# First block's norms, the order of its last products, and the expert routing, rewritten in a 256-token two-block kernel

### Which function is being tuned?

```python
x = x + m @ w_out                                   # first block, end of its mixer
h = rmsnorm(x, norm2_g)
u = causal_dwconv(h @ ffn_up, ffn_conv_w, ffn_conv_b)
x = x + (gelu(u_gate) * u_val) @ ffn_down           # end of the first block
x = rmsnorm(x, final_g)
for l in range(2):
    x = x + hybrid_mixer(rmsnorm(x, norm_mix[l]), ...)
    x = x + expert_choice_ffn(rmsnorm(x, norm_ffn[l]), ...)

def expert_choice_ffn(h, w_router, w_gate, w_up, w_down):
    aff = softmax(h @ w_router)                     # 256 x 16
    gate, idx = lax.top_k(swapaxes(aff, 1, 2), 32)  # 32 tokens for each of 16 experts
    xe = h[idx]
    ye = (silu(xe @ w_gate) * (xe @ w_up)) @ w_down
    return zeros_like(h).at[idx].add(gate * ye)
```

### What does the change do?

- Norm `first`: the identity and the parameters `pv` get a semaphore each; ScalarE's table load and TensorE's idle matmuls wait for the identity alone, those matmuls are 8 (issued ahead) and 2 instead of 24, and the product of two gains (`gain`) moves behind the scaled copies of VectorE.
- End of the first mixer: the last two pieces of the output projection are multiplied for tb 0 first and then for tb 1; the table load of Sqrt moves ahead of ScalarE's last splits, and VectorE's last split behind the norm.
- Norm `m0`: the last two pieces of the down projection are multiplied bank by bank; squares and weighted squares are in halves of 512 columns, behind each bank's addition.
- Routing, in both layers: one scaling with a broadcast instead of two, the turn of the affinities writes them in the order of the sequence, and the first max and match_replace read the bank, with no copy; three rounds of idle matmuls instead of four; the copy, turn and scaling of picked tokens are in halves, and the products take the even chunks first within each 4.

```diff
@@ -509,6 +509,8 @@
     def merged_low(l, n):
         return (dve_s if n == 3 else pool_s)["ml", l, n]
 
+    Q0, Q1, W0, B0 = (c_mx[:, 2 * i:2 * i + 2] for i in range(4))
+
     GAIN = {"first": "g1", "ffn": "g2", "m0": "gm0", "m1": "gm1"}
...
@@ -546,15 +548,19 @@
                 e.matmul(bk[b][:, 0:128], ident[:, :], ident[:, :], start=True, stop=True)
 
         def norm(tag):
-            if tag == "m0":
-                keep([(act_s, ("sq0", tag)), (dve_s, ("s2", tag, 0)), (dve_s, ("s2", tag, 1))], 4, 3)
+            if tag == "first":
+                P.wait_ge(*s_id["ident"])
+                for _ in range(8):
+                    e.matmul(bk[4][:, 0:128], ident[:, :], ident[:, :], start=True, stop=True)
+            elif tag == "m0":
+                keep([(act_s, ("sq", tag, 0, 1)), (dve_s, ("s2", tag, 1, 0))], 4, 3)
             elif tag == "m1":
                 warm(2, 6)
                 keep([(dve_s, ("sq", tag, 1)), (dve_s, ("rs", tag, 0))], 2, 3)
             else:
-                keep([(act_s, ("sq0", tag)), (dve_s, ("sq1", tag))], 4, 3)
-            if tag != "m1":
-                keep([(dve_s, ("rs", tag, 0)), (dve_s, ("rs", tag, 1))], 2, 3)
+                if tag == "ffn":
+                    keep([(dve_s, ("po", "f", 1, 0)), (dve_s, ("po", "f", 1, 1))], 4, 3)
+                keep([(dve_s, ("rs", tag, 0))], 2, 2)
             for c in range(8):
                 b = turned_at(tag, c)
                 if tag == "m1" and c == 5:
...
@@ -691,9 +697,28 @@
                 pair(p, b, npieces, k_per, rhs[bi])
                 reader[b] = [(dve_s, ("mg", l, g))]
 
+        def project_blocks(M, p):
+
+            for tb in range(2):
+                q = slice(tb * 128, (tb + 1) * 128)
+                for j in (2, 3):
+                    wh, wl = halves(p + 4 + j, 2, 512)
+                    P.wait_ge(*merged_low("f", j))
+                    for k in range(2):
+                        kk = 2 * j + k
+                        t = mm3(bk[6 + tb][:, :], M.h[:, kk, q], M.l[:, kk, q], wh[:, k, :], wl[:, k, :],
+                                start=False, stop=(kk == 7))
+                    if tb:
+                        t.then_inc(*pe_w.mark(p + 4 + j))
+                if tb == 0:
+                    t.then_inc(*pe_s.mark(("po", "f", 1)))
+                reader[6 + tb] = [(dve_s, ("po", "f", 1, tb))]
+
         def project(l, M, p):
             for i in range(2):
                 for j in range(4):
+                    if l == "f" and i == 1 and j == 2:
+                        return project_blocks(M, p)
                     wh, wl = halves(p + 4 * i + j, 2, 512)
                     P.wait_ge(*merged_low(l, j))
                     for tb in range(2):
...
             P.wait_ge(*dve_s["at", kk // 2])
-            for tb in range(2):
-                q = slice(tb * 128, (tb + 1) * 128)
-                for hf in range(2):
-                    b = 4 + 2 * tb + hf
-                    c = slice(hf * 512, (hf + 1) * 512)
-                    if kk == 0:
-                        bank_free(b)
-                    t = mm3(bk[b][:, :], AT.h[:, kk, q], AT.l[:, kk, q], wh[:, 0, c], wl[:, 0, c],
-                            start=(kk == 0), stop=(kk == 21))
-                    if kk == 21 and b < 7:
-                        t.then_inc(*pe_s.mark(("acc", "f", b)))
-            t.then_inc(*pe_w.mark(p))
+            return mm3(bk[b][:, :], AT.h[:, kk, q], AT.l[:, kk, q], wh[:, 0, c], wl[:, 0, c],
+                       start=(kk == 0), stop=(kk == 21))
+        for kk in range(20):
+            for b in range(4, 8):
+                if kk == 0:
+                    bank_free(b)
+                t = down(kk, b)
+            t.then_inc(*pe_w.mark(first["down", 0] + kk))
+        for b in range(4, 8):
+            t = down(20, b)
+            if b == 7:
+                t.then_inc(*pe_w.mark(first["down", 0] + 20))
+            t = down(21, b)
+            if b < 7:
...
@@ -1033,10 +1064,11 @@
             P.wait_ge(*dve_s["aff", l])
             bank_free(5)
             for tb in range(2):
-                t = e.transpose(bk[5][0:16, tb * 128:(tb + 1) * 128], L2[:, tb, :], ident[:, :])
+                t = e.matmul(bk[5][0:16, 0:256].rearrange("p (m a) -> p a m", a=4)[:, 2 * tb:2 * tb + 2, :], L2[:, tb, :],
+                             ident[:, :].rearrange("p (a m) -> p a m", a=2), start=True, stop=True, skip_group_check=True)
             t.then_inc(*pe_s.mark(("afft", l)))
-            reader[5] = [(dve_s, ("aft", l))]
-            keep([(dve_s, ("top", l, r)) for r in range(4)], 4, 0)
+            reader[5] = [(dve_s, ("out", l, 0))]
+            keep([(dve_s, ("top", l, r)) for r in range(3)], 4, 0)
             P.wait_ge(*dve_s["top", l, "all"])
             bank_free(6)
             for a in range(4):
...
@@ -1063,15 +1095,15 @@
                         t = e.matmul(bk[0][32 * j:32 * j + 32, 256:512], PO[:, 2 * (ex % 2) + tb, :],
                                      X[:, tb, 256 * j:256 * j + 256], start=(tb == 0), stop=(tb == 1), skip_group_check=True)
                 t.then_inc(*pe_s.mark(("gather", l, ex)))
-                reader[0] = [(dve_s, ("places", l, ex))]
+                reader[0] = [(dve_s, ("places", l, ex, 1))]
 
             def turn_tokens(ex):
-                P.wait_ge(*dve_s["places", l, ex])
-                bank_free(1)
                 for h in range(2):
+                    P.wait_ge(*dve_s["places", l, ex, h])
+                    bank_free(1)
                     t = e.transpose(bk[1][:, 256 + 128 * h:384 + 128 * h], TP[:, 128 * h:128 * h + 128], ident[:, :])
                 t.then_inc(*pe_s.mark(("places", l, ex)))
-                reader[1] = [(dve_s, ("xe", l, ex))]
+                reader[1] = [(dve_s, ("xe", l, ex, 1))]
 
             def expert_up(ex, kind, bank):
                 bank_free(bank)
@@ -1079,9 +1111,9 @@
                     for n, key, k0, nk in parts(kind, l, ex, i):
                         P.wait_ge(*s_slab[slot[n]][n])
                         w = slot_ap[slot[n]][:, 0:1024 * nk].rearrange("p (k n) -> p k n", k=nk)
-                        for k in range(nk):
+                        for k in (0, 2, 1, 3) if nk == 4 else (0, 1):
                             c = 4 * i + k0 + k
-                            P.wait_ge(*dve_s["xe", l, ex])
+                            P.wait_ge(*dve_s["xe", l, ex, c % 2])
                             for j in range(4):
                                 t = e.matmul(bk[bank][32 * j:32 * j + 32, 0:256], XE[:, c, :],
                                              w[:, k, 256 * j:256 * j + 256], start=(c == 0), stop=(c == 7))
...
@@ -1199,6 +1231,9 @@
             if tag == "m1":
                 V.wait_ge(*act_s["xn", tag, 0])
                 e.tensor_copy(X[:, 0, 0:512], bk[4][:, :]).then_inc(*dve_s.mark(("xc", 0, 0)))
+            if tag == "first":
+                V.wait_ge(*s_pv["pv"])
+                e.tensor_tensor(par("gm0", 0, 8), par("gm0", 0, 8), par("fgc", 0, 8), ALU.mult).then_inc(*dve_s.mark("gain"))
             for p in ahead[0:1]:
                 low(p)
...
@@ -1554,6 +1590,7 @@
         V.wait_ge(*dve_s["po", "f", 1, 1])
         square(flat(TMP[1]), X[:, 1, 512:1024], 0.0, c_ss[:, 3:4], ("sq1", "ffn"))
         norm("ffn")
+        split(first["wout", 0] + 7)
         reached("ffn", "DVE")
 
...
-        V.wait_ge(*dve_s["s1"])
-        e.tensor_scalar(c_ss[:, 6:8], c_ss[:, 0:2], 1e-6, 1e-12, ALU.mult, ALU.add).then_inc(*dve_s.mark(("s1", "m0")))
-        weighted_square(1)
+
+        def weighted_square(tb, h):
+            s, (to, init) = slice(512 * h, 512 * h + 512), ((W0, 1e-12), (c_ss[:, 4:6], 0.0))[h]
+            e.tensor_tensor_reduce(out=XSQ[:, tb, s], in0=XSQ[:, tb, s], in1=FG2[:, s], scale=1.0, scalar=init, op0=ALU.mult,
+                                   op1=ALU.add, accum_out=to[:, tb:tb + 1]).then_inc(*dve_s.mark(("s2", "m0", tb, h)))
+
+        def small_sum(tb, h):
+
+            to, q, w = ((B0, Q0, W0), (c_ss[:, 6:8], Q1, B0))[h]
+            V.wait_ge(*dve_s.now)
+            e.scalar_tensor_tensor(to[:, tb:tb + 1], q[:, tb:tb + 1], 1e-6, w[:, tb:tb + 1], ALU.mult,
+                                   ALU.add).then_inc(*dve_s.mark(("sb", tb, h)))
+
+        def first_weighted(b):
+            if b == 4:
+                V.wait_ge(*pool_s["fg2"])
+            elif b < 7:
+                V.wait_ge(*act_s["sq", "m0", 0, b - 5])
+                weighted_square(0, b - 5)
+                small_sum(0, b - 5)
+        add_banks("f", pe_w[N1 - 1], first_weighted)
+        V.wait_ge(*dve_s["ab", "f", 3])
+        V.wait_ge(*act_s["sq", "m0", 1, 0])
+        weighted_square(1, 0)
+        small_sum(1, 0)
+        V.wait_ge(*act_s["sq", "m0", 1, 1])
+        weighted_square(1, 1)
+        small_sum(1, 1)
+        V.wait_ge(*dve_s["sb", 0, 1])
+        e.tensor_tensor(c_ss[:, 0:2], Q0, Q1, ALU.add).then_inc(*dve_s.mark("s1"))
 
         def layer_max(l, i):
```

(79 more changed lines are left out.)

### What did one profiled run look like?

One profiled execution on the slowest core, in us unless ns is written; L12 is line 12 of the kernel. 1 busy time (PEld: TensorE's weight loads), 2 busy tenths in 40 slices (PEclk: granted clock), 3 DMA queues, 4 the chain that ended last, 5 costly groups with the idle time before them and its releaser, 6 DMA issues.

```text
span 1827.6 us, 34182 instructions
## 1 busy us (share of the span) xinstructions
PE 1548.2 (85%) x15384; PEld 1191.2 (65%) x15384; DVE 758.9 (42%) x1531; ACT 596.2 (33%) x1061; POOL 76.2 (4%) x85
## 2 busy tenths in 40 slices
PE   8999999999999999976666666999999866675665
PEld 8989998998899998543333232899996533332332
DVE  7886578887555665210110110546663111010111
ACT  5765546665455653000000000546641000000001
POOL 1020000000120001000000000001010000000000
PEclk9999999999999999988878888999999988878878
DMA  7434446544473568999999999944488999999997
GB/s 265 181 142 157 167 174 241 195 181 167 161 276 128 196 250 360 403 429 431 430 430 430 430 431 429 376 156 164 182 353 355 428 429 431 429 431 429 430 429 302
DMA packets 45681, 566.93 MB, mean 310 GB/s; under 512 B 6640, under 2 KB 7184, under 8 KB 10336
## 3 DMA queue, kind: packets, MB, share of 16 engines
q1 hardware_dynamic: 40176, 552.62, 73.9%
q0 software_dynamic: 3584, 11.51, 1.7%
q10 hardware_dynamic: 1776, 0.62, 0.1%
HBM read 563.66 MB, written 1.05 MB: 309 GB/s over the span
## 4 chain that ended last, share of the span: by engine, by line
PE 61%; DMA 33%; another core or an unknown queue 2%; DVE 2%; ACT 1%; issue 0%; DVEq 0%; ACTq 0%
DMA slab<-in_slabs 33%; PE bank L579 14%; PE bank L580 14%; PE bank L581 14%; PE bank L1086 5%; PE bank L1134 3%; PE bank L540 1%; PE bank L1152 1%; PE bank L911 1%; PE bank L970 1%; PE bank L934 1%; PE bank L1063 1%; PE bank L591 0%; PE bank L599 0%; PE bank L595 0%
## 5 line engine op out<-in xcount | busy, mean ns | idle before, releaser
L1086 PE MATMUL bank<-slab,xe 128*32 128x256 f32 x4096 | 310.8, 459 | 155.4 <-DMA slab<-in_slabs 155.0
L1174 DVE TENSOR_TENSOR wl<-slab,wh 128x1024 fp32r<-128x1024 f32 (+1 forms) x286 | 348.0, 1230 | 187.6 <-ACT wh L1811 187.3
L579 PE MATMUL bank<-hth,wh 128*128 128x256 f32 x1344 | 387.1, 288 | 0.1
L580 PE MATMUL bank<-htl,wh 128*128 128x256 f32 x1344 | 380.0, 283 | 0.0
L581 PE MATMUL bank<-hth,wl 128*128 128x256 f32 x1344 | 379.9, 283 | 0.0
L1811 ACT ACTIVATE wh<-slab 128x1024 fp32r<-128x1024 f32 (+1 forms) x286 | 296.2, 1047 | 165.9 <-PE bank L581 158.2
L1086 PEld LDWEIGHTS bank<-slab,xe 128*32 128x32 f32 x4096 | 143.5, 127 | 302.4 <-DMA slab<-in_slabs 196.5
L579 PEld LDWEIGHTS bank<-hth,wh 128*128 128x128 f32 x1344 | 257.3, 191 | 9.7 <-issue 7.5
L580 PEld LDWEIGHTS bank<-htl,wh 128*128 128x128 f32 x1344 | 257.5, 192 | 0.1
L581 PEld LDWEIGHTS bank<-hth,wl 128*128 128x128 f32 x1344 | 257.3, 191 | 0.0
L1134 PE MATMUL bank<-slab,ha 128*32 128x256 f32 x2048 | 144.1, 431 | 76.4 <-DMA slab<-in_slabs 75.0
(11 more groups left out here) (379 smaller groups left out, 2193.5 us busy)
## 6 DMA issues: line engine op xcount, KB each, us to landing
slab<-in_slabs SPq DMA_DIRECT2D x251, 2048.0 KB, 47.8
slab<-in_slabs SPq DMA_DIRECT2D x23, 1024.0 KB, 11.1
bias<-in_bias POOLq DMA_DIRECT2D x32, 192.0 KB, 3.5
bias<-in_bias POOLq DMA_DIRECT2D x8, 256.0 KB, 6.4
x<-in_x SPq DMA_DIRECT2D x2, 512.0 KB, 4.5
rg<-in_rg POOLq DMA_DIRECT2D x1, 1024.0 KB, 9.5
bt<-in_rel POOLq DMA_DIRECT2D x1, 768.0 KB, 11.5
fg<-in_final_g POOLq DMA_DIRECT2D x1, 512.0 KB, 3.8
```

What stands on the lines that cost most here:

```text
L579: e.matmul(o, wh, xh, start=start, stop=False, skip_group_check=True)
L580: e.matmul(o, wh, xl, start=False, stop=False, skip_group_check=True)
L1086: t = e.matmul(bk[bank][32 * j:32 * j + 32, 0:256], XE[:, c, :], w[:, k, 256 * j:256 * j + 256], start=(c == 0), stop=(c == 7))
L1174: e.tensor_tensor(lo, src, hi.bitcast(F32), ALU.subtract).then_inc(*dve_l.mark(p))
```

### How fast was the old version?

| what | value |
|---|---|
| time of the runs | 1830.0 us median |
| profiled execution, its own time | 1829.4 us |
| its span | 1827.6 us |
| PE, DVE, ACT busy | 85%, 42%, 33% |
| DMA, mean over the span | 310 GB/s |
| share of the chain that ended last | PE 61%, DMA 33%, DVE 2%, ACT 1% |

### What was predicted before the run?

TensorE was taken to bound the first block and both mixers, the DMA queue the experts. Start 2.3, norm ffn 0.4, norm m0 1.4 and routing 2.1 sum to 6.2 us saved: 1823.8 us, range 1820.5 to 1827.3.

### Faster or slower?

Run time stayed within half a per cent, down by 0.20%.

The changed kernel takes 1826.8 us (median of 20 runs, 1825.1 to 1833.14), the kernel before 1829.97 us (20 runs, 1828.55 to 1832.9). The ratio is 0.9980, with a 95% interval of 0.9974 to 0.9986: 2.6 to 4.8 us faster.

What follows compares the result with a forecast made beforehand.

Steps and rivals of the forecast that it cites:

- Start, 2.3 us: First block: turns can begin about 3 us earlier, partly on a slow TensorE, so 2.3 us are gained.
- microseconds saved in the first block shift everything behind them: First block and norms: TensorE bounds the first block and both mixers, so microseconds saved there shift everything behind them.
- A slower TensorE at the start, 0.7 us taken off: First block: turns and first products partly run on a slow TensorE, so about 3 us earlier counts as 2.3.
- TensorE at its slower level in the norms, 16 us lost in all: Start and norms: fewer idle matmuls, some 8 us of products at half speed, near 1840 us; chance of slower 0.03.
- Norm ffn, 0.4 us: Norm ffn: only idle matmuls go, and the moved split may take some back; 0.4 us gained.
- Norm m0, 1.4 us: Norm m0: halves leave some 0.9 us less behind the last bank, and idle matmuls ended late; together 1.4 us.
- Routing, 1.4 us a layer, 2.1 us counted: Routing of both layers: copy, scaling, idle round and halves give 1.4 us a layer; of 2.8 us, 2.1 are counted.
- The idle round: Routing: a round of idle matmuls overran the last match_replace by about 0.5 us, which is saved.
- The scaling (0.2): Routing: one scaling goes, which saves about 0.2 us.
- The copy (0.41): Routing: the copy of 0.41 us goes, and its time is saved.
- the halves: Routing: work done by halves saves 0.3 us.
- three quarters of this would count behind the DMA queue: Experts behind the routing: the queue is short of free slots, so 2.1 of 2.8 us count; lost transfer is little more.

### Why was the prediction partly right?

It gave 1823.8 us, with 1820.5 to 1827.3; the kernel takes 1826.8 us. The direction and the range held, and the gain was half of the forecast: 3.2 us instead of 6.2.

**Main cause of the outcome.** The gain is time taken off TensorE's path: 1.43 us at norm m0, 0.76 us that are left of the 2.21 at the start, less 0.25 us at norm ffn, and a part of the 0.94 us by which each of the two routings became shorter. The first three are 1.94 us by the timelines. If each routing gave 0.3 us the sum would be 2.5 us, and with all of both 3.8; 3.2 us were measured. The largest missing piece is at the start. The first product began 2.21 us earlier, but only 0.76 us of that reached the end of the mixer, because VectorE, now ahead, stood 2.0 us until 23.78 us at a wait for three small loads, fell 1 us behind its former time, and made TensorE stand until 45.62 us. With that wait put where its data are read, and nothing else changed, the last product of the mixer started 1.41 us earlier (294.82 instead of 296.23 us). That kernel took 1825.28 us; its ratio to the kernel before was 0.9968 (0.9955 to 0.9980).

**Start, 2.3 us: the size at its place was met (2.21 us), in part by luck; what was kept was not.** The step that failed is that microseconds saved in the first block shift everything behind them. They did so here only as far as the loads that the next stages wait for were there. The three loads share one semaphore and were issued 2.8 us earlier (the last at 12.50 instead of 15.33 us), and yet they were complete at 23.76 us instead of 22.21. In the kernel before that was half a microsecond ahead of VectorE, which came at 22.74 us. The DMA engines were busy all the time: in the kernel before, their share was 0.86 over the first 13 us (345 GB/s) and 0.85 over the next 17 (313 GB/s). The Trainium skill, page "DMA: Bandwidth & Descriptors", section "Issuing engines are not separate DMA queues", says that transfers started by different engines end up on the same 16 DMA engines and interleave there; the trace is in line with it, in that a load of 32 KB on ScalarE's queue took 15.5 us instead of 6.1 while slabs and two tables of other queues were moved. Why the small loads landed later than before isn't shown.

**A slower TensorE at the start, 0.7 us taken off: near in size, wrong in its cause.** The forecast let the turns begin about 3 us earlier and took off 0.7 us because TensorE would run slowly. The turns began 3.81 us earlier (8.71 instead of 12.52), and 1.60 us were lost again by the first product. The 16 turns did take 2.90 us instead of 1.91. But in a kernel with the same start and the old routing they took 1.97 us, and its first product started at 11.88 us, next to 11.97, after TensorE had waited 1.29 us for VectorE. So VectorE, which splits a weight piece before it makes the low part of the turned tokens, bounds the first product. Two misses cancelled: that the sum came out near is luck.

**TensorE at its slower level in the norms, 16 us lost in all: did not come there.** The turns of ffn and m0 took 1.86 (15 records) and 1.97 us, as before (1.91). The slower level did come elsewhere, and not in every execution. The same 32 products at the end of layer 0 took 1.93 or 3.48 us, and with it the end of that layer took 1.5 us longer in the changed kernel's own profile than in those of two kernels with the same code there. With the small loads' wait moved, the picks of layer 0 took 1.88 us instead of 1.07 at a granted clock of 0.50 (1.2 GHz). The Trainium skill, page "TensorE: Matmul & The Clock Gate", section "What's actually happening", says that the array's clock is gated by how busy TensorE has been and has two levels. The rows agree on the two levels, 0.50 and 1.00. On what went before they agree in part: 0.50 came behind a wait of 1.93 us for a slab and 1.00 behind one of 0.65 us, but 32 products of layer 1 in the changed kernel, at 1804.68 us, took 1.94 us behind a wait of 2.90 us.

**Norm ffn, 0.4 us: wrong in sign.** It was expected that fewer idle matmuls give a little and that the moved split takes some back. They gave 0.24 us, the new order of products 0.08 us, and 0.57 us were lost behind the norm, 0.47 of them where TensorE needed the split that had been moved. With the old order put back alone, the stretch from the last mixer product to the last down product fell from 192.57 to 192.08 us, below the 192.32 us of before.

**Norm m0, 1.4 us: right.** The last down product to the first product behind the norm went from 7.96 to 6.53 us. The forecast had 0.9 us from halves and 0.5 from idle matmuls. ScalarE's copies began 3.42 us behind the last down product instead of 4.14, so 0.72 us came from the halves; the other 0.71 us are what idle matmuls no longer hold up. No run has one without the other.

**Routing, 1.4 us a layer, 2.1 us counted: too much, for partly wrong reasons.** The stretch from the logits to the first expert product became 0.94 us shorter in each layer. The idle round was sized right (0.5; with the round alone put back 0.58 us were lost). The scaling (0.2) gave nothing, since idle matmuls still held TensorE at that point, and the turn behind it even started 0.10 us later. The copy (0.41) gave 0.22, since the turn that does its work takes 0.61 us instead of 0.38; the halves gave 0.24 of 0.3. The other step that was off is that three quarters of this would count behind the DMA queue. With the old routing put back alone, the end of layer 1's experts moved by 0.3 to 0.5 of the 0.94 us; against the kernel before it is 1.2 us, and two executions with the same routing differ by 0.8. In layer 0 the queue moved 0.24 MB more in 20 us, worth 0.6 us, but the landings vary too much between executions to tell what arrives. By the times, the old routing costs 1.8 us in all (ratio 0.9990 instead of 0.9980), with intervals that touch. So the share that counts stays open.

### What carries over to other kernels?

- When a stage is pulled forward, list the loads that the following stages wait for, with their landing times, and ask which of them had just been early enough. Loads that share a semaphore are waited for together. A wait that cost nothing before becomes the new bound; put each wait where its data are read.
- Idle matmuls that are meant to keep TensorE's clock up stand in its queue like work. Compare the end of each group with the time at which its next input is ready: here a round that overran was worth 0.58 us, and the copy, the scaling and the halves together 0.36.
- For an effect under 0.2%, lay the starts of the same instructions of two traces side by side, stage by stage; the total also holds differences between executions (here 1.5 us at one place). Where the code at two places is the same, compare more than one execution before you put a difference down to the change.

### What was not expected of the hardware?

- Three small loads on one semaphore (128 KB, 16 KB and a few bytes), issued 2.8 us earlier, were complete 1.55 us later (23.76 instead of 22.21 us), among 350 to 430 GB/s of other transfers.
- A turn of a 128 x 16 tile of fp32, written as a matmul on the identity with a strided result, took four records and 0.61 us for its two halves, where the transpose took two and 0.38 us. The idle matmuls on the identity, whose results aren't strided, also show two records each, and the other transposes one. So the doubled records come with the matmul; that the stride costs anything isn't shown.
- The 16 turns at the start took 181 ns each on average, and later ones 116 to 123 ns, although the window there gives a granted clock of 1.00. In the trace they start 0.21 us apart up to 10.5 us and 0.11 us apart behind that, and the trace's record of the clock begins at 10.66 us only. For the first microseconds, the durations tell the level and the clock column does not. Window of the changed kernel:

```profile
8.00:10.00 2.00, 1.84 (x9) 1.55 (x9) 0.99 (x4) 2.00 (x3) 1.22 (x2) 1.00 0.96 406
```
